# Expert weights loaded as one run of 12 KB for each partition

**Trace summary.** The page is one execution under the profiler, slowest core; times in us unless marked ns, Lnnn a source line. Parts: engine busy times, 40 slices in busy tenths (PEclk is TensorE's granted clock), DMA queues, the critical chain, the costliest instruction groups (busy, mean ns, idle before and its releaser), DMA issues.

```text
span 2170.9 us, 30250 instructions
## 1 busy us (share of the span) xinstructions
PE 1706.8 (79%) x13286; PEld 1336.6 (62%) x13286; DVE 835.4 (38%) x1210; ACT 645.1 (30%) x961; POOL 339.6 (16%) x202
## 2 busy tenths in 40 slices
PE   7886989999886899996999867657556877656464
PEld 7876889999876789996767544314223545323141
DVE  4686466644576456643532530101001542101011
ACT  5574334545574435532121211000001231000001
POOL 6764230005755230000000100000000000000000
PEclk9998999999998999997999988979797998888796
DMA  6333345645332345545312069999999138999996
GB/s 225 113 118 103 104 144 168 192 149 205 106 132 80 122 139 165 180 171 159 123 62 97 1 256 405 402 406 401 405 403 368 55 123 314 404 405 402 406 401 248
DMA packets 212908, 480.77 MB, mean 221 GB/s; under 512 B 6049, under 2 KB 116968, under 8 KB 212713
## 3 DMA queue, kind: packets, MB, share of 16 engines
q1 hardware_dynamic: 211561, 476.27, 59.8%
q0 software_dynamic: 800, 1.44, 0.4%
q10 hardware_dynamic: 416, 1.11, 0.1%
HBM read 477.76 MB, written 1.05 MB: 221 GB/s over the span
## 4 chain that ended last, share of the span: by engine, by line
PE 59%; DMA 19%; DVE 13%; ACT 4%; SPq 2%; issue 2%; DVEq 0%; ACTq 0%
PE psum L506 9%; PE psum L508 9%; PE psum L507 9%; DMA more_ring<-in_exp_w_down 8%; DMA more_ring<-in_exp_w_up 7%; PE psum L1310 5%; PE psum L962 4%; PE psum L1331 3%; PE psum L1129 3%; DMA ring<-in_exp_w_up 3%; PE psum L977 2%; SPq L142 2%; PE psum L655 2%; PE psum L1293 1%; PE psum L1353 1%
## 5 line engine op out<-in xcount | busy, mean ns | idle before, releaser
L1442 ACT ACTIVATE w_hi<-ring 128x1024 fp32r<-128x1024 f32 (+3 forms) x268 | 265.0, 1002 | 326.4 <-PE psum L508 317.6
L2019 POOL TENSOR_TENSOR ring_lo<-ring,w_hi 128x1024 fp32r<-128x1024 f32 (+3 forms) x134 | 295.4, 2232 | 353.0 <-ACT w_hi L1442 352.9
L506 PE MATMUL psum<-xT_hi,w_hi 128*128 128x256 f32 x736 | 218.3, 297 | 24.5 <-DVE hvg L2325 14.4
L2019 DVE TENSOR_TENSOR ring_lo<-ring,w_hi 128x1024 fp32r<-128x1024 f32 x134 | 163.6, 1226 | 160.8 <-ACT w_hi L1442 160.7
L507 PE MATMUL psum<-xT_lo,w_hi 128*128 128x256 f32 x736 | 214.3, 291 | 0.0
L508 PE MATMUL psum<-xT_hi,ring_lo 128*128 128x256 f32 x736 | 214.0, 291 | 0.3 <-issue 0.3
L1331 PE MATMUL psum<-more_ring,low 128*32 128x512 f32 x576 | 119.4, 789 | 120.4 <-DMA more_ring<-in_exp_w_down 78.3
L1310 PE MATMUL psum<-more_ring,xT 128*32 128x256 f32 x1920 | 156.5, 397 | 66.9 <-DMA more_ring<-in_exp_w_up 36.0
L506 PEld LDWEIGHTS psum<-xT_hi,w_hi 128*128 128x128 f32 x736 | 148.0, 201 | 32.9 <-DVE hvg L2325 14.8
L1310 PEld LDWEIGHTS psum<-more_ring,xT 128*32 128x32 f32 x1920 | 85.4, 113 | 132.1 <-DMA more_ring<-in_exp_w_up 47.9
L506 PE MATMUL psum<-x_hi,w_hi 128*128 128x256 f32 x512 | 145.5, 284 | 3.8 <-DVE x_lo L1980 3.8
(11 more groups left out here) (407 smaller groups left out, 3186.1 us busy)
## 6 DMA issues: line engine op xcount, KB each, us to landing
more_ring<-in_exp_w_down SPq DMA_DIRECT2D x48, 1536.0 KB, 21.1
more_ring<-in_exp_w_gate SPq DMA_DIRECT2D x40, 1536.0 KB, 19.2
more_ring<-in_exp_w_up SPq DMA_DIRECT2D x40, 1536.0 KB, 19.0
ring<-in_w_in SPq DMA_DIRECT2D x26, 1536.0 KB, 6.3
ring<-in_exp_w_gate SPq DMA_DIRECT2D x24, 1536.0 KB, 19.3
ring<-in_exp_w_up SPq DMA_DIRECT2D x24, 1536.0 KB, 19.0
ring<-in_w_up SPq DMA_DIRECT2D x20, 1536.0 KB, 7.0
ring<-in_w_down SPq DMA_DIRECT2D x16, 1536.0 KB, 6.7
```

What stands on the lines that cost most here:

```text
L506: pe.matmul(o, w[0], x[0], start=start, stop=False, skip_group_check=shared)
L1442: a.activation(hi, u, ACT.Copy).then_inc(*k.whi.up(n))
L2019: eng.tensor_tensor(lo, u, hi.bitcast(F32), ALU.subtract).then_inc(*k.wlo(n).up(n))
```

**Timings so far.**

- median of three runs: 2161.89 us (2160.75 to 2164.55)
- profiled execution: its time, its span: 2172.17 us, 2170.9 us
- busy, share of the span: TensorE 79%, VectorE 38%, ScalarE 30%, GpSimd 16%
- granted TensorE clock, mean: 0.902
- SyncE's DMA queue: 476.27 MB, 59.8% of 16 engines' span
- expert weights, issue to landing of a unit (median): gate 19.2, up 19.0, down 21.1 us in `more_ring`

**Reference program.**

```python
def expert_choice_ffn(xn, w_router, w_gate, w_up, w_down):
    '''Each batch row is its own routed set; every expert picks its top-C tokens, C = 2*T/E.'''
    B, T, D = xn.shape
    cap = EC_CAPACITY_FACTOR * T // N_EXPERTS           # 32 tokens an expert
    aff = jax.nn.softmax((xn @ w_router).astype(jnp.float32), axis=-1)
    g, idx = lax.top_k(jnp.swapaxes(aff, 1, 2), cap)
    bidx = jnp.arange(B)[:, None, None]
    xg = xn[bidx, idx]
    hid = jax.nn.silu(jnp.einsum('becd,edf->becf', xg, w_gate)) * jnp.einsum('becd,edf->becf', xg, w_up)
    y = jnp.einsum('becf,efd->becd', hid, w_down) * g[..., None].astype(xn.dtype)
    return jnp.zeros_like(xn).at[bidx, idx].add(y)

# in the block, for i in range(DEPTH):
h = h + expert_choice_ffn(rms_norm_2(h, ffn_norm_g[i]), router_w[i], exp_w_gate[i], exp_w_up[i], exp_w_down[i])
```

**Change tried.** A partition used to take every 128th row of a unit (four rows of 3,072 B, or three of 4,096 B); now it takes four, or three, consecutive rows, which lie in memory as one run of 12,288 B. The sums over rows must meet the same order. For gate and up, partition p of unit b now holds features 512 b + 4 p + r, so the gather picks every fourth column of `xn`, and the gains are loaded once more in that order (`xg_gain`, two loads on GpSimd's queue). For down, partition p of half c holds hidden columns 384 c + 3 p + j, so the three matmuls of the up stage each take every third column of the unit, and the down stage takes its blocks in that order. The numbers of matmuls, of loads and of bytes of weights stay as they are.

```diff
-    def load(self, sp, key, src, rows, cols):
+    def load(self, sp, key, src, rows, cols, runs=False):
+
         s = self.order.pop(0)
         self.order.append(s)
         if s in self.was:
             sp.wait_ge(*self.used.at(*self.was[s]))
         self.was[s], self.now[key] = key, (s, rows, cols)
-        sp.dma_start(self.view(key), src.rearrange("(c p) n -> p c n", p=P)).then_inc(*self.landed[s].up(key, by=16))
+        if runs:
+            t, at = self.places[s]
+            to, of = t[:, at, 0:rows * cols], src.rearrange("(p c) n -> p (c n)", c=rows)
+        else:
+            to, of = self.view(key), src.rearrange("(c p) n -> p c n", p=P)
+        sp.dma_start(to, of).then_inc(*self.landed[s].up(key, by=16))
...
+        self.xg_gain = r.take("xg_gain", [P, DEPTH, ND])
...
-            last = pe.matmul(o[:, d // 4, (d % 4) * P:(d % 4 + 1) * P], k.xn[:, tt, d * P:(d + 1) * P],
+
+            at = d // 4 * 4 * P + d % 4
+            last = pe.matmul(o[:, d // 4, (d % 4) * P:(d % 4 + 1) * P], k.xn[:, tt, at:at + 4 * P - 3:4],
                              k.pick_t[:, tt, g * P:(g + 1) * P], start=tt == 0, stop=tt == 1)
...
                         last = pe.matmul(o[32 * j:32 * j + 32, b, 0:256], k.xgT[:, r0 + r, 32 * e:32 * e + 32],
-                                         u[:, r, j * 256:(j + 1) * 256], start=r0 + r == 0, stop=r0 + r == ND - 1)
+                                         u[:, r, j:E_FF:3], start=r0 + r == 0, stop=r0 + r == ND - 1)
...
-            j, c = (r0 + r) // 2, (r0 + r) % 2
+            j, c = r, r0 // 3
...
-            m = a.activation(k.xgT[:, d, :], ps.of(*key)[:, 0, d * P:(d + 1) * P], ACT.Copy, scale=gain[:, d:d + 1])
+            m = a.activation(k.xgT[:, d, :], ps.of(*key)[:, 0, d * P:(d + 1) * P], ACT.Copy, scale=k.xg_gain[:, i, d:d + 1])
...
-            m = v.tensor_scalar(k.xgT[:, d, :], ps.of(*key)[:, 1, (d % 4) * P:(d % 4 + 1) * P], gain[:, d:d + 1], None, ALU.mult)
+            m = v.tensor_scalar(k.xgT[:, d, :], ps.of(*key)[:, 1, (d % 4) * P:(d % 4 + 1) * P], k.xg_gain[:, i, d:d + 1], None, ALU.mult)
...
+    for i in range(DEPTH):
+        g.dma_start(k.xg_gain[:, i, :].rearrange("p (b c) -> p b c", c=4), ins["ffn_norm_g_2"][i].rearrange("(b p c) -> p b c", p=P, c=4)).then_inc(
+            *k.in_c2.up(by=16))
...
     for unit in expert_units(k, i)[early:]:
-        ring.load(sp, *unit)
+        ring.load(sp, *unit, runs=True)
...
     for unit in expert_units(k, i)[:SLOTS + MORE - CLEAR]:
-        ring.load(k.nc.sync, *unit)
+        ring.load(k.nc.sync, *unit, runs=True)
```

**After the run.** Run time went down by 1.1%.

The median fell from 2162.73 us to 2139.09 us (four runs each). The ratio is 0.9887, with a 95% interval of 0.9867 to 0.9906, so the change saves between 20 and 29 us. The profiled execution took 2140.45 us, with a span of 2139.2 us. For that reason the layers are compared by themselves here, from the start of their first gather.

The account below looks back on a forecast made before the run. Transfers set the pace, DMA engines full: gate and up 501 to 482 us, down 247 to 241, together 25.6 us, of which 84/96, 22 us, lies on the path; from 2162.73 us that gave 2140 us, range 2130 to 2163.

Parts of the forecast that it names:

- The 84 units of a layer that have to wait for a free buffer: Expert layers: 84/96 of the 25.6 us saved on weight loads lies on the path, 22 us.
- The mis-sized term: 418 GB/s: Expert weight loads: a run of 12,288 B would take some 470 ns, which is 418 GB/s.
- What is added hides: Expert layers: two small early gain loads and matmuls reading every third column of a unit were thought to hide.
- the twofold that the forecast allowed: A unit's matmuls: the strided read may cost up to twice before it holds the stream up.
- The case for a slower kernel: Up matmuls 2.5 times as long, 4.8 us a unit; eight groups end at about 2240 us; slower 0.18.
- The split of long runs at 4 KB: Expert weight loads: if the chip splits long runs, only gate and up gain, 5 us: 2157 us; no chance given.

**Why the prediction was right, and what in it was off.**

**The main cause is the length of the runs, and it is as forecast.** The expert layers are paced by their weights, and runs of 12,288 B move them at 425 GB/s, where runs of 3,072 and 4,096 B moved them at 401 and 408. With the change whole, but each partition's rows landing 32 B apart so that the runs are short again, the kernel took 2173.1 us; the rates fell to 404 and 412 GB/s, and the whole gain of 24 us was gone.

**The forecast of 2140 us met the measured 2139.1 partly because two errors offset each other.** In the traces the layers became 27.9 us shorter. The 84 units of a layer that have to wait for a free buffer streamed 35.3 us faster over both layers, where the forecast had 22; the part ahead of them became 6.9 us longer, where it had 0; the part behind them, down to the last matmul of a layer, grew by 0.6 us. So the source of the gain was right, and it was luck that the sum came so close. The medians fell by 23.6 us; the traced run of before was 10 us above its median.

**The mis-sized term: 418 GB/s.** The forecast took the cost of a run from two rates, 402 GB/s for runs of 3,072 B and 407 for runs of 4,096 B, and carried the line to a run three times as long: 37.8 ns per 1,000 B and 6 ns for each run. The second rate was misread. About half of the packets in its stretch were still the runs of 3,072 B, and a sixth of those in the first stretch were already the longer ones. Stretches in which one kind lands almost alone show 401 and 408 GB/s in the same trace; the same line through these gives 37.2 ns per 1,000 B and 8 ns for each run, so 465 ns for 12,288 B, which is 423 GB/s. Measured were 462.6 ns (a sixteenth of 425 GB/s). So the form, a fixed cost a run beside its bytes, was right. The line from the measured 402 and 425 GB/s (36.9 ns per 1,000 B, about 9 ns a run) also told the rate of runs of 6,144 B beforehand: 417 GB/s expected, 419 measured. The trace of before added to the measured gain: one of its layers streamed for 335.0 us, where the kernel with the strided reads and the old loads took 331.7, since transfers of the first twelve units were still under way when it began.

The Trainium skill, DMA: Bandwidth & Descriptors, in its section on measured loads (HBM→SBUF, 128 partitions), gives 425 GB/s for a transfer of 16 MB issued from GpSimd. The trace agrees with that figure, on SyncE's queue and with loads of 1.57 MB issued one behind the other. The same page's table gives about 358 GB/s as the limit of HBM for one core, and its note under the measured loads says that this is the share when both cores of a pair stream; here one core runs the program, and the trace shows 401 to 425 from HBM.

**The step that failed: "What is added hides".** The forecast put the cost of the strided reads at nothing. The up matmuls, reading 12 bytes apart, became 1.56 times as long (four units in a row 11.1 us instead of 7.11). That stays under the twofold that the forecast allowed, and in the stream it does hide: with both reads at unit steps again and the long runs kept, the stream took 631.7 us instead of 631.4. What the forecast passed over is the start of a layer. There the ring is full and the transfers wait for the first slot that TensorE gives back, so the gather and the first unit ahead of it are on the path. In the first layer the strided gather takes 7.4 us instead of 5.6, the first slot came back 11.6 us after the gather's start instead of 8.8, and the transfers dropped to 236 GB/s meanwhile. With both reads at unit steps the kernel took 2128.8 us, so the new order of columns gives back about 10 us of what the runs save. Of these the chain of waits puts 4.4 on the two first gathers and 2.6 on the first units behind them.

The Trainium skill, SBUF — State Buffer, in its note on 16-byte lines (Door 1: The DMA port swizzle), says that reads of float32 may be up to four elements apart at no cost; the same note asks for at least two reads in a line of 16 bytes, which steps of four elements do not give. The runs here differ from the first of the two: three elements apart made the up matmuls 1.56 times as long, and four apart took a weight load from 192 to 329 ns.

**The rivals.** The case for a slower kernel needed up matmuls 2.5 times as long; they were 1.56 times. The split of long runs at 4 KB, which would have ended at 2157 us, did not occur: the trace has 24,771 packets of 8 KB or more, where it had 195, and 425 GB/s lies above what runs of 6,144 B reach, 419. Cheaper issuing is not the cause either. SyncE's queue went from 2% of the chain to 0%, but in stretches with short runs as with long ones the 16 DMA engines were full (shares of 1.03 and 1.01), so loads were waiting for them. Two readings of the new profile fell as well. The chain of waits gives TensorE 70%, but taking some 20 us of its work out of every group left the stream as long as it was. The granted clock rose from 0.902 to 0.925, but with the strided reads kept and the old loads put back it was 0.919 and the kernel took 2168.1 us.

The strided reads cost 10.3 us beside the long runs and 4.8 us beside the short ones by the timed medians, though the parts ahead of the stream grew alike, by 7.0 and 7.5 us. The traces tell most of this apart. Beside short runs the longer start of the first layer cost nothing: before the change the transfers there never paused (402 GB/s while the first gather ran), and that part and the stream behind it took 343.9 us together with either reads. Two things stay open: 1.8 us at the ends of the layers between strided reads and reads at unit steps, and what the medians have beyond the traces (10.3 us against 8.5, 4.8 against 2.7).

**What to carry to other kernels.**

Where a stage is paced by loads and the DMA engines are already full, the length of the contiguous run still counts at 3 to 12 KB: here 401, 408, 419 and 425 GB/s with runs of 3, 4, 6 and 12 KB. A rate that stands for one size of run is read from a stretch in which that size lands alone. An order that makes the runs longer moves its cost into the reads of the matrix engine; look where that engine has slack, and separately at the start of the stage, where the buffers are full and the first matmuls decide when the stream goes on. A chain that names an engine for 70% does not make it the limit while the transfers run at full rate beside it.

**What the runs showed of the hardware that was not expected.**

Strided reads of float32 were not free: 12 bytes apart, 7.11 became 11.12 us for 96 matmuls of 256 columns, three side by side; 16 bytes apart, a load of 128 columns of weights went from 192 to 329 ns, both at the full clock. At the lower clock, 0.50, the load at unit steps took 333 ns and the strided one 329 to 337, so there the load itself became no longer.

The loads became faster while each took longer from issue to landing. Here are the issues of the page after, with the median us to landing as the last column:

```profile
more_ring<-in_exp_w_down SPq DMA_DIRECT2D x48, 1536.0 KB, 31.1
more_ring<-in_exp_w_gate SPq DMA_DIRECT2D x40, 1536.0 KB, 25.7
more_ring<-in_exp_w_up SPq DMA_DIRECT2D x40, 1536.0 KB, 31.4
```

Before, these were 21.1, 19.2 and 19.0 us. At 425 GB/s a unit passes in 3.70 us, so by an estimate from these numbers about eight units were now under way at once, where there had been five; the longer time to landing was no sign of a slower queue here.
